# Column halves on the partition halves: the own tokens of a hybrid conv/SSM + PEER decoder layer, from the SSM output to the end

**Profile.** The page is one execution under the profiler, slowest core; times in us unless marked ns, Lnnn a source line. Parts: engine busy times, 40 slices in busy tenths (PEclk is TensorE's granted clock), DMA queues, the critical chain, the costliest instruction groups (busy, mean ns, idle before and its releaser), DMA issues.

```text
span 468.0 us, 3499 instructions; the slowest of 8 cores (459.7 to 468.0 us)
## 1 busy us (share of the span) xinstructions
PE 354.9 (76%) x1124; PEld 139.1 (30%) x1124; DVE 267.5 (57%) x598; ACT 78.2 (17%) x179; POOL 74.4 (16%) x85
## 2 busy tenths in 40 slices
PE   0049999999999999995680876965877877686572
PEld 0034543446735445331240211411222221121110
DVE  2356427869643557362345587547863587754456
ACT  1000013325211120500122113100030112200010
POOL 3000000000000000000004231432325223434400
PEclk9999999999599998977695898989999889999997
DMA  6999995989999998179998999799999999999960
GB/s 188 330 305 306 328 324 158 293 236 282 305 329 325 341 342 293 47 213 321 343 334 249 312 333 333 279 317 336 333 374 282 338 334 327 339 332 336 340 255 22
DMA packets 24683, 137.03 MB, mean 293 GB/s; under 512 B 4564, under 2 KB 4692, under 8 KB 11224
## 3 DMA queue, kind: packets, MB, share of 16 engines
q1 hardware_dynamic: 13432, 69.49, 46.3%
q0 software_dynamic: 9216, 67.11, 42.5%
q10 hardware_dynamic: 2016, 0.19, 0.3%
HBM read 136.52 MB, written 0.26 MB: 292 GB/s over the span
## 4 chain that ended last, share of the span: by engine, by line
PE 51%; DMA 28%; DVE 11%; issue 5%; ACT 2%; POOL 1%; SPq 0%; DVEq 0%; POOLq 0%
DMA expert_rows<-in_uv,expert_index 21%; PE banks L1318 10%; PE banks L993 10%; PE banks L1003 7%; PE banks L1013 6%; DMA cond_raw<-in_w_cond 5%; PE banks L1022 4%; DMA weights<-in_w_all 2%; PE banks L974 2%; PE banks L1033 2%; PE banks L1134 2%; PE banks L1235 1%; DVE cond_sums L569 1%; DVE act_of_token L918 1%; DVE expert_rows L929 1%
## 5 line engine op out<-in xcount | busy, mean ns | idle before, releaser
L1318 PE MATMUL banks<-expert_rows,act_of_token 128*64 128x512 f32 x256 | 131.1, 648 | 61.7 <-DVE act_of_token L918 61.6
L322 POOL DMA_INDIRECT expert_rows<-in_uv,expert_index x64 | 69.9, 1092 | 368.3 <-DVE expert_index L879 238.3
L929 DVE CUSTOM_DVE_ANT_0 expert_rows<-expert_rows,u_twice 128x1024 f32<-128x1024 f32 x64 | 78.3, 1223 | 70.0 <-DMA expert_rows<-in_uv,expert_index 69.7
L1318 PEld LDWEIGHTS banks<-expert_rows,act_of_token 128*64 128x64 f32 x256 | 33.4, 145 | 154.2 <-DVE act_of_token L918 98.6
L569 DVE SCALAR_TENSOR_TENSOR cond_sums<-cond_raw,c_act,cond_sums 128x1024 f32<-128x1024 f32 x42 | 53.8, 1281 | 25.1 <-DMA cond_raw<-in_w_cond 24.6
L993 PE MATMUL banks<-xT,early_weights 128*128 128x512 f32 x96 | 44.7, 628 | 1.4 <-DVE xT L603 1.4
L613 DVE SCALAR_TENSOR_TENSOR conv_sums<-banks,ssm_conv_w,conv_sums 128x511 f32<-128x511 f32 (+3 forms) x36 | 24.0, 670 | 21.3 <-ACT conv_sums L350 20.4
L527 ACT ACTIVATE act<-h 128x1 f32<-128x1 f32 x64 | 12.6, 200 | 127.9 <-DVE h L929 127.9
L974 PE MATMUL banks<-ones,cond_sums 128*128 128x1 f32 x64 | 9.2, 274 | 28.7 <-DVE cond_sums L569 28.7
L1013 PE MATMUL banks<-weights,u_own 128*66 128x512 f32 x64 | 29.4, 613 | 0.0
L993 PEld LDWEIGHTS banks<-xT,early_weights 128*128 128x128 f32 x96 | 19.2, 202 | 25.4 <-issue 24.9
(11 more groups left out here) (211 smaller groups left out, 304.0 us busy)
## 6 DMA issues: line engine op xcount, KB each, us to landing
weights<-in_w_all SPq DMA_DIRECT2D x34, 1024.0 KB, 13.7
cond_raw<-in_w_cond SPq DMA_DIRECT2D x48, 512.0 KB, 9.6
early_weights<-in_w_all SPq DMA_DIRECT2D x4, 1024.0 KB, 13.1
xT<-in_xT SPq DMA_DIRECT2D x2, 1024.0 KB, 12.3
keys<-in_keysT SPq DMA_DIRECT2D x1, 1024.0 KB, 14.4
expert_rows<-in_uv,expert_index POOLq DMA_INDIRECT x64, 10.6
gate_rows<-in_b_cond SPq DMA_DIRECT2D x1, 512.0 KB, 14.5
gate_rows<-in_b_cond SPq DMA_DIRECT2D x1, 256.0 KB, 17.4
```

The costliest lines, as they stand in the source:

```text
L322: pool.indirect_dma_start(uv[:, i % SLOTS, :], None, a["uv"], bass.IndirectOffsetOnAxis(ap=eidx[:, j, k:k + 1], axis=0))\
L929: dve.tensor_tensor_reduce(u, u, xd[:, :], 1.0, 0.0, ALU.mult, ALU.add, hcol[:, i:i + 1])\
L1318: ins = pe.matmul(bank[2 + h][0:TOK, :], diag[:, i % 2, :], uv[:, i % SLOTS, D + h * 512:D + (h + 1) * 512], start=(i == 0), stop=(i == TI ...
```

**Starting point.**

- median of 3 runs: 467.4 us (467.33 to 471.59)
- the profiled execution: 469.71 us, span of its slowest core 468.0 us
- spans of the 8 cores: 459.7 to 468.0 us, granted clock 0.904 to 0.920
- PE / DVE / ACT / POOL busy: 354.9 / 267.5 / 78.2 / 74.4 us
- bytes moved per core: 137.03 MB, mean 293 GB/s
- chain that ended last: PE 51%, DMA 28%, DVE 11%, issue 5%

**Reference program.**

```python
def layer_norm(x, g, b):
    mu = jnp.mean(x, -1, keepdims=True)
    var = jnp.mean(jnp.square(x - mu), -1, keepdims=True)
    return (x - mu) * lax.rsqrt(var + LN_EPS) * g + b
...
    # hybrid_mixer: short gated conv beside the state space part, 16 heads of 64, 2 groups of 8 heads
    y = ssd_chunked(xh, dt, a, bs, cs)                       # y_diag + y_off, per head
    y = (y + xh * d_skip[:, None]).reshape(bsz, seqlen, 1024)
    y_ssm = group_rms_norm(y * jax.nn.silu(z), ssm_norm_w, SSM_GROUPS)
    mix = jnp.concatenate([y_sc, y_ssm], axis=-1) @ w_out
...
x = layer_norm(ALPHA * x + (1.0 + gate1) * mix, ln1_g, ln1_b)
u2 = x * (1.0 + scale2) + shift2
# peer_ffn(u2): 8 heads pick 16 of 16384 experts for each token
    h = jnp.einsum('td,thkd->thk', xt, expert_u[et])
    act = jax.nn.gelu(h, approximate=False) * gt
    ffn = jnp.einsum('thk,thkd->td', act, expert_v[et])
x = layer_norm(ALPHA * x + (1.0 + gate2) * ffn, ln2_g, ln2_b)
```

**Change tried.** From the SSM output on, the tiles of the own tokens have 128 partitions and 512 columns: partitions 0 to 63 hold columns 0 to 511 of the 64 tokens, partitions 64 to 127 hold columns 512 to 1023 of the same tokens. Products with 64 output rows write both halves of one bank, one after the other. VectorE and ScalarE then treat all 1024 columns in one instruction of 512. A layer norm's statistics are taken per half (`bn_stats`, `bn_aggr`), and two products with constant 128x128 matrices (mean of the halves, half of their difference) give mean and variance of the whole row on both halves; the mean part of the variance is the square of the half difference. The residual is added by VectorE instead of by products. In the last seven tiles `act_of_token(i-1)` stands ahead of the dot product of tile i. The queries wait for both units of a head pair at once, and the two stores of the result are issued by SyncE and ScalarE.

```diff
-        g1, g2 = sb("gate1_rows", [P, D]), sb("gate2_rows", [TOK, D])
+        g1, g2 = sb("gate1_rows", [P, GW]), sb("gate2_rows", [P, GW])
...
+        def half(h):
+            return slice(h * TOK, (h + 1) * TOK)
...
-                for g in range(NG):
-                    act.activation(xtok[:, g * GW:(g + 1) * GW], y[:, g * GW:(g + 1) * GW], ACT.Square,
-                                   accum_out=ssum[:, 0, g:g + 1]).then_inc(s["ysum"], 1)
+                act.activation(xtok[:, :], y[:, :], ACT.Square, accum_out=ssum[:, 0:1]).then_inc(s["ysum"], 1)
...
+                def variance(i):
+                    dve.wait_ge(s["pair_mm"], i + 1)
+                    link(dve.tensor_copy(mvd[:, i, :], bank[5][:, 0:3]))
+                    dve.scalar_tensor_tensor(out=var[:, i:i + 1], in0=mvd[:, i, 2:3], scalar=mvd[:, i, 2:3],
+                                             in1=mvd[:, i, 1:2], op0=ALU.mult, op1=ALU.add).then_inc(s["var"], 1)
...
-                for h in range(2):
-                    hs = slice(h * 512, (h + 1) * 512)
-                    dve.tensor_tensor(g1[:, hs], bank[4 + h][:, :], g1[:, hs], ALU.mult).then_inc(s["mix_gated"], 1)
-                for h in range(2):
-                    dve.wait_ge(s["mixed"], h + 1)
-                    half_stats(0, h, bank[2 + h][0:TOK, :])
-                mean_variance(0)
+                link(dve.tensor_tensor(g1[:, :], bank[4][:, :], g1[:, :], ALU.mult))
+                link(dve.tensor_tensor(g1[:, :], g1[:, :], xa[:, :], ALU.add))
+                half_stats(0, g1[:, :])
+                variance(0)
                 mean_shift(0)
...
+                    if i > TILES - 8:
+                        act_of_token(i - 1)
                     dve.wait_ge(gathered[i % SLOTS], 16 * (i // SLOTS + 1))
...
-                    if i:
+                    if 0 < i <= TILES - 8:
                         act_of_token(i - 1)
...
-                for h in range(2):
-                    hs = slice(h * 512, (h + 1) * 512)
-                    dve.wait_ge(s["sum_mm"], h + 1)
-                    link(dve.tensor_tensor(g2[:, hs], bank[2 + h][0:TOK, :], g2[:, hs], ALU.mult))
-                    link(dve.tensor_tensor(xa[:, hs], g2[:, hs], xa[:, hs], ALU.add))
-                    half_stats(1, h, xa[:, hs])
+                dve.wait_ge(s["sum_mm"], 1)
+                link(dve.tensor_tensor(g2[:, :], bank[2][:, :], g2[:, :], ALU.mult))
+                link(dve.tensor_tensor(xa[:, :], g2[:, :], xa[:, :], ALU.add))
+                half_stats(1, xa[:, :])
...
-                def gate_half(g, h, o, rows):
+                def gate_halves(g, o):
                     pe.wait_ge(s["cond_used"], KD * (g + 1))
-                    pe.matmul(o[0:rows, :], ones[:, 0:rows], csum[:, g % 2, h * 512:(h + 1) * 512],
-                              start=True, stop=True).then_inc(s["gate_mm"], 1)
+                    for h in range(2):
+                        pe.matmul(o[half(h), :], ones[:, 0:TOK], csum[:, g % 2, h * GW:(h + 1) * GW],
+                                  start=True, stop=True).then_inc(s["gate_mm"], 1)
...
-                    pe.matmul(bank[4 + g][0:TOK, :], cT[:, g, :], state[:, g * GW:(g + 1) * GW], start=True, stop=True)\
-                        .then_inc(s["yoff_mm"], 1)
+                    ins = pe.matmul(bank[4][half(g), :], cT[:, g, :], state[:, g * GW:(g + 1) * GW], start=True, stop=True)
+                ins.then_inc(s["yoff_mm"], 1)
...
+                def halves_together(i):
+                    pe.wait_ge(s["stats"], i + 1)
+                    pe.matmul(bank[5][:, 0:2], both[:, :], mv[:, i, :], start=True, stop=True)
+                    pe.matmul(bank[5][:, 2:3], apart[:, :], mv[:, i, 0:1], start=True, stop=True).then_inc(s["pair_mm"], 1)
...
                     for h in range(2):
-                        ins = pe.matmul(bank[2 + h][0:TOK, :], diag[:, i % 2, :],
+                        ins = pe.matmul(bank[2][half(h), :], diag[:, i % 2, :],
                                         uv[:, i % SLOTS, D + h * 512:D + (h + 1) * 512], start=(i == 0),
                                         stop=(i == TILES - 1))
```

More of the change, by code:

```diff
@@ L446, in _ @@
                 act.wait_ge(s["xo_mm"], 1)
[L447 to L448 removed]
+                act.activation(xtok[:, :], bank[0][:, :], ACT.Copy).then_inc(s["xo_out"], 1)
                 pieces_done(SC0 + 24)
@@ L543, in _ @@
                 ln_rstd(1)
+                act.wait_ge(s["scaled"], 1)
+                act.dma_start(out[:, GW:D], xa[half(1), :]).then_inc(s["stored"], 16)
             @block.vector
@@ L1052, in dt_tokens @@
                     pe.wait_ge(s["dtr_out"], 1)
[L1053 to L1056 removed]
+                    for c in range(PRIOR):
+                        pe.matmul(bank[7][:, 48 + c * SH:48 + (c + 1) * SH], dtr[:, c * P:(c + 1) * P], sel_dt[:, :],
+                                  start=True, stop=True)
+                    for h in range(2):
+                        ins = pe.matmul(bank[7][half(h), 48 + PRIOR * SH:48 + TT * SH], dtr[:, OWN0:], sel_dt[:, :],
                                         start=True, stop=True)
@@ L1140, in own_tokens @@
                     pe.wait_ge(s["xde"], PRIOR)
-                    for j in range(KB):
-                        ins = pe.transpose(bank[j // 4][0:TOK, (j % 4) * P:(j % 4 + 1) * P], xbT[:, j, OWN0:], ident[:, :])
+                    for j in range(4):
+                        for g in range(NG):
+                            ins = pe.matmul(bank[0][half(g), j * P:(j + 1) * P], xbT[:, 4 * g + j, OWN0:], ident[:, :],
+                                            start=True, stop=True)
                     ins.then_inc(s["xo_mm"], 1)
@@ L1275, in queries @@
                     for i in range(2):
+                        unit_wait(pe, Q0 // 2 + 2 * j + i)
+                    for i in range(2):
                         if not j:
                             pe.wait_ge(s["u2T"], i + 1)
-                        paired_unit(Q0 // 2 + 2 * j + i, bank[1], u2T, 4 * i)\
-                            .then_inc(*((s["half_q"], 1) if j else (s["piece"], 2)))
+                        for u in range(2):
+                            for p in range(2):
+                                kk = 2 * i + p
+                                ins = pe.matmul(bank[1][half(p), :], u2T[:, 4 * u + kk, :],
+                                                unit(Q0 // 2 + 2 * j + u)[:, kk * 512:(kk + 1) * 512],
+                                                start=(i + u == 0), stop=(i + u == 2))
+                    ins.then_inc(*((s["queries"], 1) if j else (s["piece"], 4)))
                 def transposed_queries(j):
```

377 lines of the change are left out of this document (173 added, 204 removed).

**Predicted.** PE was taken to bound the kernel until z, transfers the tiles, a VectorE and PE chain the end. 3.2 + 1.6 + 1.7 + 1.5 + 3.8 = 11.8 us, 467.4 to 455.6; own range 453 to 458.5, overall 450 to 461.

**Effect.** The edit saved 2.6% of the run time.

The changed kernel takes 457.5 us (median of 10, 455.07 to 460.76) against 469.4 us for the kernel before (median of 10, 467.33 to 471.59): ratio 0.974, 95% interval 0.971 to 0.978, 11.9 us faster. The profiled execution took 456.02 us.

What follows compares the result with a forecast made beforehand.

Steps and rivals of the forecast that it cites:

- The rival in which the clock falls: Among the tiles: PE's clock drops, a pair takes 1.9 us, no tile gain, smaller end gain; 458.0 us, chance 0.17.
- (a): PE's chain until z is done: a gate sum goes and products pair; 3.2 us, from 0.9 to 5.8.
- (b): From z to the DMA issues it holds back: fewer gating instructions, weight units issued earlier; 1.6 us, from 0.5 to 1.8.
- (c): Last output unit to first gather: VectorE adds the residual instead of PE; 1.7 us, from 0.9 to 2.2.
- (d): The tiles: paired passes close dips in the transfers, otherwise nothing; 1.5 us, from 0 to 3.5.
- (e): The end, behind the last dot product: paired passes and fewer VectorE instructions; 3.8 us, from 2.8 to 4.2.
- Nothing upstream: Rival: until z nothing is gained, as short products don't pair or others absorb it; 458.8 us, chance 0.15.
- the transfers eat it: Rival: memory sets the arrival of unit 29 and the tiles, so only the end counts; 463.6 us, chance 0.07.
- The slower rival: Among the tiles: more gathers in flight lower each core's rate, tiles take 19 us longer; 474.6 us, chance 0.04.
- The drain: 128-row products between 64-row work: changing tiling mode drains PE; 1.0 us off the gain with some five more changes.

Runs made afterwards that it cites:

- e3: Changed kernel with the second half of the first layer norm's gate sum back behind the decay rows; decay rows to token pieces 3.80 us instead of 1.91.
- e4: Changed kernel with decay rows and the product with the decays ordered group by group, neighbours on the same half; first output product at 187.5 us, 2.4 later.
- e8: Changed kernel with the last four condition tiles issued behind weight unit 29 and the keys; 456.1 us, ratio 0.964 to the kernel before.
- e1: Kernel before with only the two products of a tile put on different partition halves; 465.9 us, ratio 0.993.
- e2: Changed kernel with two idle paired products into an unused bank behind each of tiles 0 to 62; 455.2 us, ratio 0.972 to the kernel before.
- e6: Changed kernel with `act_of_token` behind the next tile's dot product in the last seven tiles too; last dot product to end of VectorE 8.6 us instead of 8.1.
- e12: Changed kernel with condition tiles issued behind the weights, eight gather buffers and idle products behind tiles 55 to 62; 447.3 us, ratio 0.954 to the kernel before.

**Why the prediction was right, and where it was not.**

The time, 457.5 us, lies in the range 450 to 461 and 1.9 above the 455.6 forecast; the median before had been taken as 467.4 and is 469.4 over 10. The difference, 11.9 us, was forecast as 11.8. The rival in which the clock falls had 9.4 and 458.0, and the clock did fall. The terms behind the sum were not right one by one: three came out larger and two smaller, and they cancel. That the sum came within 0.1 us is luck. Of its own signs two missed: the first query stands 7.3 us behind the last output product instead of 6.5 to 7, and the last dot product is 11.2 us ahead of the end instead of under 10.

- **(a) 3.2 forecast, 6.1 measured, just outside its range (0.9 to 5.8).** The mechanism held, the sizes didn't. By the mean of the cores, the step from the decay rows to the token pieces gave 3.6 us (5.47 to 1.91) where 2.0 was taken. Two terms were taken at half for no reason that a row showed. The slow stretch was to move onto the token pieces: from them to the product with the state it is 50.85 us before and after, and e3 finds 0.5 of 1.9 us at most. And the short products pair almost fully (3.24 to 1.90 us, e4). The product with the state gave 0.85 as forecast (0.9), the one with the decays 0.9 (0.3): its bound, L1308's 0.063 us a pass, came from passes of twice the columns, and at the low clock a paired pass of 64 columns takes 0.059. The rest, 1.5 us in the first half of z (5.26 to 3.77), was in no term. The low clock that followed the short products before no longer reaches into z on six of the eight cores. Against it, the first gate sum and the decay sums lose 0.6 together.
- **(b) 1.6 forecast, 1.8 measured.** The two weight units were issued 1.74 us earlier against the output products, 1.75 forecast. Together with (a), the time without transfers from z to unit 27 shrank from 14.0 to 6.3 us in the mean; e8 took the rest away.
- **(c) 1.7 forecast, 1.0 measured.** Between the slowest cores, the ones whose rows I read, it is 1.7: 8.7 us became 7.0. The mean is lower for two reasons. On two cores before, PE's additions took 1.93 us at the full clock and not 3.69. And on six cores after, the statistics pair took 1.0 us at the low clock and not 0.62: (2 x 1.7 + 6 x 0.4) / 8 is the missing 0.7. The term was read from one core at one state of its clock.
- **(d) 1.5 forecast, 2.9 in the table, within 0 to 3.5, and the reason in part.** Closing dips was to give it, by a shorter catching up of PE. The time without transfers did fall, from 4.6 to 2.8 us, which is 1.8 of the 2.9, and three tiles behind the queries take 2.74 us instead of 5.31. That the cores share the memory, so that a dip of one is partly used by another, no run here shows. But the step "the buffer is free a microsecond sooner, and the engines are full anyway: nothing", with its "a queue that is full doesn't care how full", did not hold. At a share of 0.94 to 0.99 the time still goes with the gathers in flight: 9.8 us for the sixth buffer, 1.5 for the seventh and eighth. A buffer is worth 3.2 us of lead, the spacing of the tiles. By these slopes an issue 0.8 us earlier (landing 10.8 to 11.6 in the mean) would be worth between 0.2 us (the slope above six buffers) and 2.4 (the one below); in e1, where landing grew by 0.4, at most 1.2. e1 shows that the pairing causes the gain. That part of it comes by this path is an estimate from the slopes.
- **(e) 3.8 forecast, 2.0 measured, below its range (2.8 to 4.2).** The low clock took 1.0 of the 1.8 that are missing (e2, mean of the cores), as the rival priced it with 2.8 or 2.9. On the four cores of e2 that had the full clock throughout the end, last dot product to the end of VectorE is 6.8 us where it was 10.5: 3.7, so the instructions were counted rightly. Another 0.4 are the stores, priced at nothing: the first no longer goes out during the last VectorE instruction. The early `act_of_token` is worth 0.5 (e6).
- **The rivals.** "The clock falls among the tiles" (0.17) happened: 0.64 and 0.50, a pass of a pair at 0.5 us in most tiles, 0.42 in the mean of the line. Its other step, that (d) is then nothing, did not: the stretch was shorter at the low clock and no shorter with the clock at 0.93 (e2). "Nothing upstream" is out by (a), "the transfers eat it" by (b). The slower rival, that more gathers in flight lower the rate, did not happen: 325 GB/s before, 333 after, 335 with eight buffers (means of the cores, from 252 and from 246 us on).
- **The drain.** The prediction had named 1.0 us against the change for products of 128 rows between products of 64, and had left it out of its sum. The two statistics products, at 0.62 us and the full clock, lie inside the 0.5 to 1.26 that it had from rows, and the head mean between products of 64 rows still takes the 0.63 us that it took. The Trainium skill (TensorEngine Tiling (Array Packing), Key Properties) says that changing the tiling mode drains the engine. No run here separates that from the length of such a chain, and the gain did not fall short at these places by 1.0 us.

**What stays open.** By what share the pairing of the tile products shortens the stretch through earlier gathers, and by what share through fewer dips. In most tiles a pair at the low clock takes 2.00 us, no less than two in a row at the full clock (1.93), so nothing is won there; what is won comes from the tiles behind the queries, and no run separates the dips that they close from the gathers that they release earlier. And what the new issue order gives to the kernel before.

**What to carry to other kernels.**

Count in-flight transfers before calling a queue full: at a DMA share of 0.94 to 0.98 there were still 9.8 us between five buffers and six, and 1.5 to 3.5 between six and eight. Making an engine faster in a stretch where it already waits may lower its clock, so price what stands behind that stretch at the low clock, or keep the engine busy shortly ahead of the chain that ends the kernel. When transfers are put in another order, ask who waits for those that moved back: of the 8.7 us that the output projection gained by it, 6.2 went to the condition tiles. And read a term that depends on the clock from all cores, not from the slowest alone.

**What the runs showed of the hardware that I had not expected.**

- Pairing the tile products alone took the granted clock from 0.90 to 0.92 down to 0.62 to 0.65 over 190 us (e1). Tiles close behind one another still ran at the full clock (12 passes in 2.74 us), tiles behind a pause at the low one. Idle products brought it back to 0.93 (e2); behind the last eight tiles only, they were enough for the end (e12: the four passes in 1.10 us instead of 2.00).
- Products of 64 columns run side by side as long ones do: 0.059 us a pass with alternating halves against 0.101 in groups of eight on one half, both at the low clock (e4).
- 128-row gathers of 1 MB by 8 cores at once: 316, 333 and 335 GB/s a core with 5, 6 and 8 buffers.
